# Sums of weights moved from GpSimd to VectorE, and other orders and banks at the stage borders

### What does this kernel compute?

```python
D_MODEL, D_FF = 1024, 2816

def rms_norm(x, g):
    xf = x.astype(jnp.float32)
    y = xf * lax.rsqrt(jnp.mean(xf * xf, axis=-1, keepdims=True) + EPS)
    return (y * g.astype(jnp.float32)).astype(x.dtype)

def swiglu(x, w13, w2):
    a, b = jnp.split(x @ w13, 2, axis=-1)
    return (jax.nn.silu(a) * b) @ w2

    for i in range(DEPTH):
        j = i // N_MIXERS
        h = rms_norm(x, norm_g[i, 0])
        ...
        x = x + rms_norm(m, norm_g[i, 1])
        h = rms_norm(x, norm_g[i, 2])
        x = x + rms_norm(swiglu(h, ffn_w13[i], ffn_w2[i]), norm_g[i, 3])
```

### What does the change do?

The sums of weights leave GpSimd. On VectorE, w_sum does one of a pair's five sums at a time: for the first summed pair among the head's sums of inputs, for the others one behind the last difference of each of the sets 1 to 5 of the pair before. Ten of the fifteen sums of inputs stay in the head; the five of g = 2 go into sets 1 to 3. At the border of stage 3, the last tile's statistics, ev(3, 14) and ev(3, 15), the transposes and the banks of the first units come in another order. In the second layer's head the units of pair 0 come earlier, and its buffer counts as free from then on. One down-projection tile of stage 5 moves before the first transpose, and one Exp and one Ln of GLA change places.

```diff
@@ -94,7 +94,8 @@
     if li == 0:
         return [(f, g) for gg in ((0,), (1,), (3,), (2,), (4,), (5,)) for g in gg for f in (0, 1)]
-    return [(f, g) for f in range(4) for g in (0, 1, 3)] + [(f, g) for g in (4, 2, 5) for f in range(4)]
+    return ([(f, g) for f in range(4) for g in (0, 1, 3)] + [(f, 4) for f in range(4)]
+            + [(f, g) for n in (0, 2) for g in (2, 5) for f in (n, n + 1)])
 
 
@@ -337,7 +338,7 @@
         v_hs, v_ps = sig("hsums"), sig("psums")
 
-        p_pow, p_c, p_ln, p_q, p_ws = sig("pow"), sig("const"), sig("pln"), sig("pq"), sig("wsums")
+        p_pow, p_c, p_ln, p_q = sig("pow"), sig("const"), sig("pln"), sig("pq")
 
         held = {}
@@ -365,7 +366,7 @@
         BANKS = {3: [[4, 5], [0, 1], [2, 3]], 5: [[0, 1], [2, 3], [4, 5]], 8: [[4, 5], [0, 1], [2, 3]],
                  "f0": [[0, 1], [2, 3], [4, 5], [6, 7]], "f1": [[4, 5], [6, 7], [0, 1], [2, 3]]}
-        HEAD0 = [[6, 7], [2, 3], [4, 5], [6, 7], [2, 3], [0, 1], [4, 5], [6, 7], [0, 1], [2, 3], [4, 5], [6, 7]]
+        HEAD0 = [[0, 1], [6, 7], [2, 3], [0, 1], [6, 7], [2, 3], [4, 5], [6, 7], [0, 1], [2, 3], [4, 5], [6, 7]]
 
         def four(li, s_):
@@ -629,7 +630,7 @@
                 take(e, ("set", li, s_), four(li, s_), [(v_mul, ("s1", li, s_)), (v_mul, ("s2", li, s_)),
                                                          (a_silu, ("s1", li, s_)), (a_silu, ("s2", li, s_))])
-                e.wait_ge(*p_ws.at((li, n)))
+                e.wait_ge(*v_hs.at(("w", li, n)))
                 e.wait_ge(*v_hs.at((li, g)))
                 product(a2, W, 0, fs, lambda kc: hT[:, 4 + kc, gcols(3 + g)], True, ("m5", li, s_))
@@ -657,8 +658,7 @@
                 last_head()
                 ring[name] = 0
-                for n in range(HEADP[li]):
-                    mm.table["pair", li, n] = mm.n
+                mm.table["pair", li, HEADP[li] - 1] = mm.n
                 three_on(li, 0, *sets[0])
                 for s_ in range(1, len(sets)):
@@ -674,10 +674,10 @@
             for i in range(11):
                 f_unit(0, *hu[i], HEAD0[i])
-                if i == 1:
-                    norm_t(3, 14, [0])
+                if i == 2:
+                    norm_t(3, 14, [4])
                 if i == 4:
-                    norm_t(3, 15, [1])
+                    norm_t(3, 15, [5])
             f_inner(0, lambda: f_unit(0, *hu[11], HEAD0[11]))
 
@@ -742,7 +742,9 @@
 
             w2_first(0, 5)
-            for t in ROWS[2:-3]:
+            w2_tile(0, 5, 2, None)
+            norm_t(5, 0, [6])
+            for t in ROWS[3:-3]:
                 w2_tile(0, 5, t, lambda t=t: between(5, t))
             w2_last(5, TILES[13:16])
@@ -1030,6 +1032,8 @@
             for i in range(12, 23):
                 f_unit(1, *hu[i], nxt("f1", BANKS["f1"]))
+                if i == 19:
+                    mm.table["pair", 1, 0] = mm.n
             f_inner(1, lambda: f_unit(1, *hu[23], nxt("f1", BANKS["f1"])))
             w2_first(1, 8)
@@ -1188,7 +1192,7 @@
 
             def norms(s_):
-                for t in TILES if s_ == 3 else TILES[:13]:
+                for t in TILES[:15] if s_ == 3 else TILES[:13]:
                     if t > 0:
                         hbc(s_, t - 1, xof(s_, t - 1), free_hb(s_, t - 1))
@@ -1202,7 +1206,10 @@
             norms(3)
             hu = head_units(0)
+            sq_out(3, 15)
+            hbc(3, 14, xof(3, 14), free_hb(3, 14))
             silu_f(0, *hu[0])
+            sq_in(3, 15, xof(3, 15))
             silu_f(0, *hu[1])
             hbc(3, 15, xof(3, 15), free_hb(3, 15))
@@ -1345,8 +1352,8 @@
                 if not first: sq_out(6, a - 1)
                 if more: exp_g(n1)
+                if more: ln_g(n1)
                 if more: exp_g(n0)
-                if more: ln_g(n1)
                 if not more: filler()
                 if more: ln_g(n0)
@@ -1617,6 +1624,25 @@
                 tt(o, o, ps(bank["fb", li, f, g], NG), ALU.mult).then_inc(*v_mul.up(("f", li, f, g)))
 
+            def w_sum(li, n, k):
+
+                R, W = raw[n % 3], wsum[n % 2]
+                A11, A12, A21, A22 = R[:, 0:4, :], R[:, 4:8, :], R[:, 8:12, :], R[:, 12:16, :]
+                if k == 0:
+                    e.wait_ge(*landed_raw[n % 3].at((li, n)))
+                    if n - 2 >= HEADP[li]:
+                        e.wait_ge(*mm.at(("pair", li, n - 2)))
+                if k == 3:
+                    e.wait_ge(*v_hs.at(("new", li, n)))
+                o, p, q, op = ((W[:, 0:4, :], A11, A12, ALU.add), (W[:, 4:8, :], A21, A22, ALU.add),
+                               (W[:, 8:12, :], A11, A22, ALU.add), (A12, A12, A22, ALU.subtract),
+                               (A21, A21, A11, ALU.subtract))[k]
+                x = tt(o, p, q, op)
+                if k == 2:
+                    x.then_inc(*v_hs.up(("new", li, n)))
+                if k == 4:
+                    x.then_inc(*v_hs.up(("w", li, n)))
+
             def h_sum(li, g, k):
 
@@ -1671,7 +1697,12 @@
                     mul_1(li, s_ - 1, *sets[s_ - 1])
                     mul_2(li, s_ - 1, *sets[s_ - 1])
+                    if s_ < 4:
+                        for k in ((0, 1), (2, 3), (4,))[s_ - 1]:
+                            h_sum(li, 2, k)
                     a2_less_b1(li, s_)
+                    if s_ % 6 > 0 and sets[s_][0] + 1 < TAILP:
+                        w_sum(li, sets[s_][0] + 1, s_ % 6 - 1)
                 seed_b2(li, len(sets) - 1)
                 for i, (f, g) in enumerate(tail_units()):
@@ -1679,10 +1710,15 @@
                         mul_2(li, len(sets) - 1, *sets[-1])
 
-            SUMS = [(g, k) for g in range(3) for k in range(5)]
+            def early_sum(li, i):
+
+                if 5 <= i < 10:
+                    w_sum(li, HEADP[li], i - 5)
+                else:
+                    h_sum(li, i // 10, i % 5)
 
             def norms(s_):
-                for t in TILES if s_ == 3 else TILES[:13]:
+                for t in TILES[:15] if s_ == 3 else TILES[:13]:
                     out1(s_, t)
                     out2(s_, t)
@@ -1698,13 +1734,19 @@
             norms(3)
             hu = head_units(0)
+            out1(3, 15)
+            out2(3, 15)
             for i in range(11):
+                f_mul(0, *hu[i])
+                if i == 0:
+                    in1(3, 15)
+                if i == 2:
+                    ev(3, 14)
                 if i == 4:
                     ev(3, 15)
-                f_mul(0, *hu[i])
                 if i >= 3:
-                    for g, k in SUMS[2 * (i - 3):2 * (i - 3) + 2]:
-                        h_sum(0, g, k)
+                    for j in range(2 * (i - 3), min(2 * (i - 3) + 2, 15)):
+                        early_sum(0, j)
             f_inner(0)
 
@@ -1933,8 +1975,8 @@
             for i, (f, g) in enumerate(head_units(1)[12:23]):
                 f_mul(1, f, g)
-                for q, k in SUMS[2 * i:2 * i + 2]:
-                    h_sum(1, q, k)
+                for j in range(2 * i, min(2 * i + 2, 15)):
+                    early_sum(1, j)
             f_inner(1)
             for t in TILES[:-1]:
@@ -1979,18 +2021,6 @@
                         *landed_raw[n % 3].up((li, n) if h else (li, n, "a"), 16))
 
-            def w_sums(li, n):
-
-                e.wait_ge(*landed_raw[n % 3].at((li, n)))
-                R, W = raw[n % 3], wsum[n % 2]
-                A11, A12, A21, A22 = R[:, 0:4, :], R[:, 4:8, :], R[:, 8:12, :], R[:, 12:16, :]
-                e.tensor_tensor(out=W[:, 0:4, :], in0=A11, in1=A12, op=ALU.add)
-                e.tensor_tensor(out=W[:, 4:8, :], in0=A21, in1=A22, op=ALU.add)
-                e.tensor_tensor(out=W[:, 8:12, :], in0=A11, in1=A22, op=ALU.add).then_inc(*p_ws.up((li, n, "new")))
-                e.wait_ge(*p_ws.at((li, n, "new")))
-                e.tensor_tensor(out=A12, in0=A12, in1=A22, op=ALU.subtract)
-                e.tensor_tensor(out=A21, in0=A21, in1=A11, op=ALU.subtract).then_inc(*p_ws.up((li, n)))
-
             def f_weights(li):
 
@@ -2001,12 +2031,9 @@
                 e.wait_ge(*mm.at(("m", s_, S)))
                 e.memset(gS2[:, :, :], 0.0).then_inc(*p_c.up(("gS20", li)))
-                w_sums(li, HEADP[li])
                 for n in range(3, NPR):
                     e.wait_ge(*mm.at(("pair", li, n - 3)))
                     bring_pair(li, n)
-                    if HEADP[li] < n - 1 < TAILP:
-                        w_sums(li, n - 1)
                 e.wait_ge(*mm.at(("pair", li, TAILP - 1)))
 
```

### What did one profiled run look like?

The page is one execution under the profiler, slowest core; times in us unless marked ns, Lnnn a source line. Parts: engine busy times, 40 slices in busy tenths (PEclk is TensorE's granted clock), DMA queues, the critical chain, the costliest instruction groups (busy, mean ns, idle before and its releaser), DMA issues.

```text
span 1628.5 us, 32094 instructions; the slowest of 8 cores (1620.1 to 1628.5 us)
## 1 busy us (share of the span) xinstructions
PE 1573.9 (97%) x10356; PEld 918.5 (56%) x10356; DVE 893.6 (55%) x1629; ACT 626.7 (38%) x1234; POOL 439.8 (27%) x461
## 2 busy tenths in 40 slices
PE   8999999998899999999999999998999999999998
PEld 5544665544566666644445566665665666664443
DVE  4787654555766666134334666667666566632232
ACT  4433333444244444133325555555433344421111
POOL 2224200113444641211112332224233535310000
PEclk9999999999899999999999999999999999999999
DMA  9975720334233431984286233348244424256222
GB/s 232 157 104 77 115 60 25 132 141 112 36 37 43 53 33 21 154 160 125 108 157 145 87 108 105 107 115 175 84 95 53 53 27 53 27 99 145 107 105 103
DMA packets 114690, 157.93 MB, mean 97 GB/s; under 512 B 7938, under 2 KB 82980, under 8 KB 114532
## 3 DMA queue, kind: packets, MB, share of 16 engines
q0 software_dynamic: 69536, 55.94, 26.3%
q1 hardware_dynamic: 44848, 99.89, 19.6%
q10 hardware_dynamic: 148, 0.05, 0.0%
HBM read 168.09 MB, written 43.71 MB: 130 GB/s over the span
## 4 chain that ended last, share of the span: by engine, by line
PE 84%; DVE 4%; issue 4%; ACT 4%; DMA 2%; POOL 1%; DVEq 0%; ACTq 0%; POOLq 0%
PE ps L623 25%; PE ps L567 10%; PE ps L561 10%; PE ps L521 7%; PE ps L427 6%; PE ps L799 6%; PE ps L613 4%; PE ps L617 4%; PE ps L785 3%; PE ps L738 2%; PE ps L389 2%; DMA slotk<-sg_w_in 1%; DVE ps L1395 1%; ACT hb L1051 1%; PE ps L707 1%
## 5 line engine op out<-in xcount | busy, mean ns | idle before, releaser
L2022 POOL TENSOR_TENSOR stat<-stat,mhalf 128x1 f32<-128x1 f32 (+1 forms) x170 | 104.4, 620 | 740.9 <-DVE stat L1407 354.2
L623 PE MATMUL ps<-hsum,raw 128*128 128x344 bf16 x1632 | 273.4, 310 | 0.1
L623 PEld LDWEIGHTS ps<-hsum,raw 128*128 128x128 bf16 x1632 | 160.0, 98 | 79.6 <-issue 0.7
L1395 DVE TENSOR_TENSOR gh<-gh,ps 128x344 bf16<-128x344 bf16 x264 | 126.1, 509 | 114.6 <-PE ps L617 55.3
L623 PE MATMUL ps<-hT,wsum 128*128 128x344 bf16 x816 | 152.4, 309 | 5.8 <-POOL raw L1992 3.6
L1407 DVE TENSOR_SCALAR stat<-stat 128x1 f32<-128x1 f32 x63 | 9.6, 152 | 261.6 <-ACT hb L1051 241.7
L1051 ACT ACTIVATE hb<-ps 128x1024 bf16<-128x1024 f32 x60 | 61.1, 1018 | 207.8 <-PE ps L567 169.7
L521 PE MATMUL ps<-hT,slot 128*128 128x512 bf16 (+2 forms) x640 | 123.2, 338 | 1.0 <-DVE vg L1546 1.0
L799 PE MATMUL ps<-slot,hT 128*128 128x512 bf16 x512 | 119.9, 382 | 3.1 <-ACT Vt L1244 1.1
L561 PE MATMUL ps<-slotk,gh 128*128 128x512 bf16 x550 | 122.8, 379 | 0.0
L567 PE MATMUL ps<-slotk,gh 128*128 128x512 bf16 x550 | 122.8, 379 | 0.0
(11 more groups left out here) (252 smaller groups left out, 2639.1 us busy)
## 6 DMA issues: line engine op xcount, KB each, us to landing
xb<-xr SPq DMA_DIRECT2D x47, 512.0 KB, 3.9
raw<-ffn_w POOLq DMA_DIRECT2D x44, 512.0 KB, 9.9
xr<-xb SPq DMA_DIRECT2D x42, 512.0 KB, 2.9
slotk<-ffn_w POOLq DMA_DIRECT2D x10, 1024.0 KB, 24.4
Sch<-st_in SPq DMA_DIRECT2D x16, 512.0 KB, 5.7
sts<-Sch SPq DMA_DIRECT2D x16, 512.0 KB, 4.2
xb<-xp SPq DMA_DIRECT2D x15, 512.0 KB, 3.6
yp<-xb SPq DMA_DIRECT2D x15, 512.0 KB, 2.6
```

Of the source, the lines that this page charges most:

```text
L623: x = e.matmul(ps(b, NG), w[:, k0 + kc, fs], moving(kc), start=first and kc == 0, stop=kc == 3, skip_group_check=not first)
L1395: return e.tensor_tensor(out=out, in0=a, in1=b, op=op)
L2022: e.tensor_tensor(out=st(t, b, n), in0=st(t, a, n), in1=mhalf[:, 0:n], op=ALU.pow).then_inc(*p_pow.up(key))
```

### How fast was the old version?

| | before |
|---|---|
| median of 3 runs | 1626.19 us (1624.96 to 1626.48) |
| the profiled execution | 1630.08 us, span of its slowest core 1628.5 us |
| TensorE busy (matmul) | 1573.9 us, 97% |
| VectorE, ScalarE, GpSimd busy | 893.6, 626.7, 439.8 us |
| 385 to 433 us (border of stage 3 and the first feed-forward) | TensorE busy 36.80 of 48, granted clock 0.89 |
| 433 to 660 us (sets of the first layer) | TensorE busy 226.85 of 227, granted clock 1.00 |
| 1222 to 1268 us (head and first sets of the second layer) | TensorE busy 40.38 of 46, granted clock 0.93 |
| 1268 to 1440 us (sets of the second layer) | TensorE busy 171.92 of 172, granted clock 1.00 |

### Faster or slower?

Run time went up by 1.0%.

| | before | changed |
|---|---|---|
| median | 1626.34 us (1624.96 to 1626.6, 4 runs) | 1644.03 us (1642.79 to 1644.75, 4 runs) |
| ratio, 95% interval | | 1.0105 [1.0092, 1.0118] |
| span of the slowest core, profiled execution | 1628.5 us | 1642.9 us |
| median of the eight cores' spans, same execution | 1623.05 us | 1640.8 us |

The changed kernel is 17.7 us slower.

A forecast was written before the change was run, and what follows sets the result against it. The prediction took TensorE, busy 97% of the span, to bound the kernel. It summed 1626 us plus 35 us of cost less 26 us of gain to 1635 us, between 1622 and 1646, with slower at 0.70.

The forecast's parts named there:

- the chain has 0.25 us of room, a sum takes more: Last difference to seed in a set: 0.25 us of room, a sum about 0.6 us, TensorE waits near 0.27 us.
- the fifth sum costs 0.95 us: Next pair's first product reads the summed weights; due at 482.68, it would start near 483.6, 0.95 us late.
- The sum of the cost: Feed-forward sets: 2.0 us a pair, 15 pairs, 30 us; moved sums of inputs 5 us; 35 us in the total.
- the size of the gain: Waits at the borders, smaller waits, lower-clock losses, down-projection and hiccups were to go: together 26 us.
- The wait of 3.6 us on GpSimd's sums: One of three TensorE waits at the borders (8.9, 3.6 and 2.0 us), claimed to go: 3.6 us gained.
- The 5 us for matmuls at a lower granted clock: After the border waits TensorE runs slower, groups of eight taking 2.45 us instead of 1.33; estimated gain 5 us.
- the 8.9 us wait: TensorE's wait at the first border, claimed to go: 8.9 us gained.
- the 2.0 us wait of the second head: TensorE's wait at the border in the second layer's head, claimed to go: 2.0 us gained.
- The 4 us of small waits: Smaller TensorE waits around the three border waits, claimed to go with them: 4 us gained.
- The 1 to 2 us of hiccups where GpSimd's sums begin: TensorE's hiccups at the start of GpSimd's sums, claimed to go: 1 to 2 us gained.
- the 2 forecast: Behind the first down-projection tiles, a gain of 2 us was claimed.
- The strongest way to the other side: In the sets, four sums hide and only the fifth costs 0.7 us: losses 14 us, 1615 us; faster had chance 0.16.

### Why was the prediction right on the direction and low on the size?

The main cause of the loss, in one sentence: each sum of weights was put on VectorE between the last difference of a set and the seed (the sum that VectorE writes to PSUM and for which TensorE's next products, a1 and b2, wait), and the fifth one right ahead of the next pair's first product; moving the same 75 operations behind the difference m4 - m5, where VectorE was idle, and nothing else, took the kernel from 1644.0 to 1612.3 us (the kernel before took 1626.3 and 1627.7 us beside the two). The forecast, 1635 us, had the right sign and mechanism; the measured 1644.0 us lies near the upper end of its range, and the loss is 17.7 us where 9 were forecast.

- **The step "the chain has 0.25 us of room, a sum takes more" held.** The forecast said that a sum lasts about 0.6 us, pushes the seed by 0.4 and stops TensorE for 0.27 us. A sum lasted 0.68 us, the seed began 1.03 instead of 0.63 us after the difference, and the gap ahead of a1 was 0.28 us.
- **The step "the fifth sum costs 0.95 us" nearly held.** TensorE's list of waits has 15 waits on it, 15.0 us; from start to start one cost 1.12 us. With the sums one set earlier in 13 of the 15 pairs, the waits of those pairs were gone, and the kernel took 1631.5 and 1633.8 us.
- **The sum of the cost was near.** Forecast: 30 us for the weights and 5 us for the five sums of inputs moved into sets 1 to 3 of each layer, 35 in all. On core 3 the two stretches of sets grew by 20.1 and 17.8 us, 37.9 together. With the sums of weights moved to the idle place, 2.3 and 2.8 us of it were left, the price of the sums of inputs (2.4 us a layer by the distance of the sets around them).
- **The step that failed is the size of the gain: 26 us forecast, 18.5 found on core 3** (13.2 at the first head, 4.1 in the first down-projection, 2.2 in the second head, less 1.0 in GLA). The terms were read from the trace of core 0, the slowest of an execution that took 1630.1 us where the median is 1626.3. On core 0 itself they nearly came: it lost 13.0 us, so at the same cost of 38 us it gained 25. On the other cores less could be gained:
  - The wait of 3.6 us on GpSimd's sums was core 0's alone; the other seven had 0 to 1.6 us, and core 3, on which this account rests, none. It hangs on when a pair of weights lands: GpSimd began that pair's sums at 1253.2 us on core 0 and at 1245.4 on core 3.
  - The 5 us for matmuls at a lower granted clock: behind the 8.9 us wait every core restarted slowly, and it cost core 3 2.3 us. Behind the 2.0 us wait of the second head only three cores did, 0, 2 and 7 (core 0: eight matmuls in 2.32 us instead of 1.33 at 1233.9 us).
  - The 4 us of small waits were 1.0 and 0.6 us in the first head. A third one, of 0.8 us ahead of it, went too, but the head began only 0.1 us earlier.
  - The 1 to 2 us of hiccups where GpSimd's sums begin were not found on core 3. With the sums of weights in the idle place and none on GpSimd, its sets lasted 2.3 and 2.8 us longer than before, and the sums of inputs alone made 2.4 and 2.3 of that.
  - The down-projection gave more: 4.1 us instead of the 2 forecast. Behind its wait of 2.2 us, 22 matmuls had taken 6.60 us instead of 4.91 on core 3; core 0 had no such slow restart, and its stretch gained 2.2 us.

  The forecast's own terms add up to 26.5 to 27.5 us, not 26. The slow restart in the first head of core 3, kernel before:

```profile
411.18 2.45 PE L617 MATMUL ps<-hT,raw 128*128 128x344 bf16 x8 [8.89 <-DVE hT L1395]
413.42 2.50 PE L613 MATMUL ps<-hT,raw 128*128 128x344 bf16 x8
415.71 1.44 PE L617 MATMUL ps<-hT,raw 128*128 128x344 bf16 x8
416.99 1.33 PE L613 MATMUL ps<-hT,raw 128*128 128x344 bf16 x8
```

- **GLA was left out of the sum, and its 1.0 us stays unexplained.** With one Exp and one Ln exchanged, the transposes got a new wait on the Ln's output, 4.1 us in six pieces, against 1.0 us less in another. But the four kernels of the experiments keep the exchange and this wait, and on core 3 their GLA stretch took 339.1, 340.7, 339.0 and 339.6 us, where the kernel before took 339.5 there and 336.7 to 340.4 on the eight cores. So the exchange is not shown to be the cause.
- **The strongest way to the other side did not come.** It was that the four ordinary sums hide in the drains and the semaphore's time and only the fifth costs 0.7 us (with 5 us for the sums of inputs that makes 15.5 us of losses, not the 14 it gave). The gap of 0.28 us in each set with a sum shows that it does not.
- **What made the first border wait.** The forecast counted the 8.9 us as gone but did not say by which part of the change. With the first pair's sums given back to GpSimd and every new order and bank kept, a wait of 6.9 us came back, and core 3's first head took 35.9 us instead of 26.6 (39.8 before the change). So GpSimd's sums beside VectorE's made most of the loss there, 9.3 of 13.2 us; the remaining 3.9 belong to the other parts of the change, which no run parts.

### What carries over to other kernels?

Where TensorE has no idle time, an operation added to another engine costs what it puts into a dependent chain beyond that chain's slack, not its duration: the same 0.68 us cost 0.28 us, 1.1 us or nothing, by its place in the set. So look for the stretch in which the engine waits for an input that comes later anyway, and check what the last of a series releases. Before a wait is counted as a gain, see whether all cores have it: the slowest core of one execution had 7.5 us in the second layer's sets that core 3 did not have.

### What did the runs show of the hardware?

In this case a VectorE operation with two bf16 inputs in SBUF was held up by GpSimd's operations of the same kind. Alone, a sum of 1376 elements a partition lasts 0.87 us; beside GpSimd's five sums one lasted 7.73 us, longer than three of GpSimd's 2.13 us. Of GpSimd's own, some took 2.57 and 2.74 us. In the second layer's head the two engines rather took turns: the longest sum of inputs lasted 2.79 us and GpSimd's 2.25 to 2.75. VectorE's operations with an input in PSUM were not lengthened (0.52 us for the one shown here). In the kernel before:

```profile
L1395 DVE TENSOR_TENSOR hsum<-hT x15: 861/868/7730, 400.8 to 428.9; 128x1376 bf16<-128x1376 bf16 x15
...
483.45 2.15 POOL L1987 TENSOR_TENSOR wsum<-raw 128x1024 bf16<-128x1024 bf16 x1
...
484.54 0.52 DVE L1395 TENSOR_TENSOR ps<-ps,m5s 128x344 f32<-128x344 f32 x1 [0.96 <-ACT m5s L1151]
```

The first line is the tile's view (duration in ns: shortest, median, longest), the others are of the timeline. The Trainium skill, SBUF — State Buffer, section "SBUF: two separate sides", says that VectorE and GpSimd share one pair of ports as an exclusive lock, also for a VectorE operation with two SBUF inputs while GpSimd reads SBUF, and that the loser blocks. The trace agrees: of the operations shown, those lengthened have two SBUF inputs. In the first head the 7.73 us are longer than three of GpSimd's operations, so there one VectorE operation was passed over for several in a row.
